# Turning the first rows unscaled and applying the spread inverse roots where the columns leave PSUM

**Profile.** The page is one execution under the profiler, slowest core; times in us unless marked ns, Lnnn a source line. Parts: engine busy times, 40 slices in busy tenths (PEclk is TensorE's granted clock), DMA queues, the critical chain, the costliest instruction groups (busy, mean ns, idle before and its releaser), DMA issues.

```text
span 1423.5 us, 16025 instructions
## 1 busy us (share of the span) xinstructions
PE 1257.0 (88%) x6660; PEld 677.1 (48%) x6660; DVE 389.8 (27%) x979; ACT 227.1 (16%) x467; POOL 66.0 (5%) x119
## 2 busy tenths in 40 slices
PE   6999999999999999989999998565699999966656
PEld 5886654445444444445565554121246666422212
DVE  1792311211211121131562232010036334210002
ACT  3022200110011001121261120000014313000001
POOL 0000000000000000000321100000013201000000
PEclk9999899999999999999999999878899999987788
DMA  8954679999999999998503279999996044899996
GB/s 269 389 213 145 236 298 416 422 422 420 422 422 420 421 422 420 422 397 333 178 24 119 89 288 422 422 421 421 420 392 251 31 148 170 344 422 421 421 422 267
DMA packets 89350, 462.63 MB, mean 325 GB/s; under 512 B 13578, under 2 KB 15804, under 8 KB 39612
## 3 DMA queue, kind: packets, MB, share of 16 engines
q1 hardware_dynamic: 88988, 460.52, 80.7%
q10 hardware_dynamic: 288, 1.05, 0.2%
HBM read 460.49 MB, written 1.05 MB: 324 GB/s over the span
## 4 chain that ended last, share of the span: by engine, by line
PE 38%; issue 34%; DMA 19%; DVE 4%; SPq 2%; ACT 2%; POOL 1%; POOLq 0%; DVEq 0%
PE psum L625 36%; DMA weight_ring<-w_up 9%; DMA weight_ring<-w_down 6%; SPq L561 2%; DMA weight_ring<-w_gate 2%; DMA moe_spare_slot<-w_down 2%; PE psum L1814 1%; PE psum L705 1%; ACT columns L755 1%; PE psum L735 1%; POOL l_head_stats L2358 1%; ACT normed_rows L2282 0%; DVE r_affinityT L2650 0%; DMA shape_constants<-constants 0%; DVE r_top L2649 0%
## 5 line engine op out<-in xcount | busy, mean ns | idle before, releaser
L625 PE MATMUL psum<-weight_ring,moe_slots 128*64 128x512 f32 (+1 forms) x1664 | 336.3, 654 | 50.9 <-DMA weight_ring<-w_up 33.3
L625 PEld LDWEIGHTS psum<-weight_ring,moe_slots 128*64 128x64 f32 (+1 forms) x1664 | 98.0, 132 | 230.6 <-issue 228.5
L625 PE MATMUL psum<-weight_ring,moe_hiddenT 128*64 128x512 f32 (+1 forms) x744 | 170.5, 646 | 25.9 <-DMA moe_spare_slot<-w_down 19.8
L625 PE MATMUL psum<-weight_ring,columns 128*128 128x512 f32 (+2 forms) x416 | 151.0, 521 | 0.7 <-ACT columns L755 0.7
L625 PE MATMUL psum<-columns,weight_ring 128*128 128x256 f32 x576 | 127.3, 382 | 2.5 <-ACT columns L755 2.5
L625 PEld LDWEIGHTS psum<-columns,weight_ring 128*128 128x128 f32 x576 | 110.3, 192 | 18.0 <-ACT columns L755 2.0
L1516 ACT ACTIVATE slots_out_high<-psum,moe_slot_weight 128x512 fp32r<-128x512 f32 x48 | 32.9, 687 | 524.9 <-PE psum L625 524.9
L1476 DVE TENSOR_TENSOR moe_gated<-moe_gated,psum 128x512 f32<-128x512 f32 x24 | 25.1, 1044 | 318.0 <-PE psum L625 318.0
L625 PEld LDWEIGHTS psum<-weight_ring,columns 128*128 128x128 f32 x416 | 76.2, 193 | 70.1 <-issue 68.0
L625 PEld LDWEIGHTS psum<-weight_ring,moe_hiddenT 128*64 128x64 f32 (+1 forms) x744 | 49.5, 132 | 117.0 <-issue 113.8
L625 PE MATMUL psum<-moe_pick,normed_rows 128*128 128x128 f32 x768 | 95.2, 285 | 4.6 <-DVE moe_pick L1444 4.6
(11 more groups left out here) (274 smaller groups left out, 1232.9 us busy)
## 6 DMA issues: line engine op xcount, KB each, us to landing
weight_ring<-w SPq DMA_DIRECT2D x155, 1024.0 KB, 17.9
weight_ring<-w_up SPq DMA_DIRECT2D x64, 1024.0 KB, 23.8
weight_ring<-w_down SPq DMA_DIRECT2D x42, 1024.0 KB, 26.5
weight_ring<-w_gate SPq DMA_DIRECT2D x40, 1024.0 KB, 26.0
weight_ring<-w_in SPq DMA_DIRECT2D x18, 1024.0 KB, 14.0
moe_spare_slot<-w SPq DMA_DIRECT2D x18, 1024.0 KB, 17.6
moe_spare_slot<-w_down SPq DMA_DIRECT2D x15, 1024.0 KB, 26.7
squares<-w SPq DMA_DIRECT2D x9, 1024.0 KB, 19.5
```

What stands on the lines that cost most here:

```text
L625: return c.pe.matmul(o, lhsT, rhs, start=start, stop=stop)
```

**Starting point.**

| what | before |
|---|---|
| time, median of three | 1425.6 us |
| time of the profiled execution | 1424.76 us |
| span of the profile | 1423.5 us |
| PE busy | 1257.0 us (88%) |
| DVE busy | 389.8 us (27%) |
| ACT busy | 227.1 us (16%) |
| POOL busy | 66.0 us (5%) |
| DMA queue q1, share of 16 engines | 80.7% |

**Task.**

```python
def rmsnorm(x, g):
    xf = x.astype(jnp.float32)
    r = lax.rsqrt(jnp.mean(xf * xf, axis=-1, keepdims=True) + EPS)
    return (xf * r).astype(x.dtype) * g

h = rmsnorm(x, norm_mix_g[l])                       # x (1, 256, 1024)
# mixer_block: first line
proj = jnp.einsum("bsd,dc->bsc", h, w_in)           # w_in (1024, 2560)
```

**Patch.** The first rows are turned as they were loaded. In the meantime the inverse roots are computed; VectorE multiplies the identity by them (one 128x128 product for each row tile), TensorE multiplies a matrix of ones by that, which puts the 256 roots on every partition in bank 7, and VectorE copies them to SBUF. VectorE then takes all four quarters out of PSUM, multiplied by the gain and by the spread roots in one instruction for each chunk. ScalarE only squares its tile.

```diff
-SCALED = [n for n in TURNED if n == ("mix", 0) or n[0] == "memory"]
+SCALED = [n for n in TURNED if n[0] == "memory"]
...
-    return (0, 1, 2, 3) if name == ("memory", 1) else (0, 2)
+    return {("memory", 1): (0, 1, 2, 3), ("mix", 0): ()}.get(name, (0, 2))
...
+def scalar_first_norm(c):
+    scalar_mean_square(c, ("mix", 0), c.x)
+    c.act.wait_ge(*c.mean_sq.of(("mix", 0)))
+    c.act.wait_ge(*c.gains_loaded)
+    c.act.wait_ge(c.eps_set, 1)
...
+def vector_first_norm(c, banks=(0, 1, 2, 3)):
+
+    vec, name = c.vec, ("mix", 0)
+    vec.wait_ge(*x_ready(c, name))
+    vector_mean_square(c, name, c.x)
+    vec.wait_ge(*c.const_loaded)
+    vec.wait_ge(*c.rstd.of(name))
+    for t in range(TT):
+        last = vec.tensor_scalar(c.row_roots[:, t, :], c.ident, c.stats[:, 2, t:t + 1], None, ALU.mult)
+    last.then_inc(c.roots, 1)
+    vec.wait_ge(*c.gains_loaded)
+    vec.wait_ge(c.roots, 2)
+    vec.tensor_copy(c.root_wide[:, :], c.psum[:, ROOT_BANK, 0:T]).then_inc(*c.v_own.next())
+    vec.wait_ge(*c.v_own.all())
+    for j in range(4):
+        vec.wait_ge(*c.turned.of(name, j))
+        for dst, src, gain in turned_columns(c, name, j, banks):
+            last = vec.scalar_tensor_tensor(out=dst, in0=src, scalar=gain, in1=c.root_wide[:, :], op0=ALU.mult, op1=ALU.mult)
+        last.then_inc(*c.cols_in_v.next(name, j))
...
+ROOT_BANK = 7
...
 def tensor_first_mixer(c):
     pe = c.pe
     pe.wait_ge(*c.const_loaded)
-    tensor_turn_rows(c, ("mix", 0), c.xr, (0, 1, 2, 3))
+    tensor_turn_raw(c, ("mix", 0), (0, 1, 2, 3))
+
+    pe.wait_ge(c.roots, 1)
+    for t in range(TT):
+        last = mm(c, c.psum[:, ROOT_BANK, t * P:(t + 1) * P], c.ones, c.row_roots[:, t, :])
+    last.then_inc(c.roots, 1)
     tensor_part(c, 3, fresh=("mix", 0))
...
     vec.memset(c.eps_col[:, :], EPS).then_inc(c.eps_set, 1)
-    vec.wait_ge(*c.const_loaded)
-    vector_norm(c, ("mix", 0))
+    vector_first_norm(c)
...
-    scalar_norm(c, ("mix", 0))
+    scalar_first_norm(c)
```

More of the change, by code:

```diff
@@ L438, in signals @@
     c.part_kept = sig("w_in_part_kept", [(p,) for p in (3, 4, 2, 0)])
+    c.roots = sem("row_roots_placed_and_spread")
     c.rows_turned1 = sem("channel_rows_turned")
@@ L849, in first_memory @@
     c.sq = c.junk[:, :, :].rearrange("p t (c n) -> p (t c) n", n=T)
+    c.row_roots = sb("row_roots", [P, TT, P], first)
+    c.root_wide = sb("row_roots_wide", [P, T], first)
     c.mean = sb("layer_mean", [P, T], first)
```

**Estimate beforehand.** TensorE's wait for squared, rooted and scaled rows was taken to bound the first 16 us; part 3 starting 2.2 to 2.3 us earlier reaches the end: 1425.6 - 2.3 = 1423.3 us, between 1421.0 and 1425.6 us.

**Effect.** The kernel needs nearly the same time, 0.24% less.

The changed kernel takes 1420.27 us, the median of seven runs (1419.86 to 1421.20); the kernel before takes 1424.58 us in seven runs of its own (1421.95 to 1426.11). The ratio is 0.9976, with a 95% interval of 0.9967 to 0.9985: 3.4 us less of 1424.6, between 2.1 and 4.7. The profiled execution took 1420.27 us with a span of 1418.9 us, against 1424.76 us with a span of 1423.5 us before.

What follows compares the result with a forecast made beforehand.

Steps and rivals of the forecast that it cites:

- The bound of the start: First 16 us: TensorE waits for the slowest scaling, ending at 12.19 us, then runs without a gap, so the gain reaches the end.
- that step: Later loads: released by TensorE's own progress, so the gain at the start should reach the end, 1423.3 us.
- The sum at the start: Constants at 7.69 us to part 3 near 13.5 us, through transposes, spreading, copy and two products: 2.2 to 2.3 us earlier.
- VectorE alone for all quarters: Part 3: VectorE makes each quarter in 0.88 us against about 3.57 us of matmuls, so it keeps ahead.
- The term that was mis-sized: Start of part 3: 2.2 to 2.3 us earlier, taken as the whole gain of 2.3 us.
- The size of the result: Whole kernel: 1423.3 us, 0.16% less; faster by over 0.2% with 0.27, within 0.2% with 0.67, slower with 0.06.
- The way to a slower result: Ahead of part 3: 1.4 us idle brings slow pace, about 2 us, shifted clock adds 2 us: 1427.5 us; slower 0.06.
- the counter-argument: Ahead of the memory pieces: a wait of 3.04 us is followed by matmuls at the full pace.

**Why the prediction was right, and where it fell short.**

**The main cause.** The first 16 transposes no longer wait for the squares, the power and the scaling of the rows. They start when the constants land, at 7.47 us instead of 12.34 us; the spreading of the roots, the copy and the first two products then put 2.44 us between the last transpose and part 3 (11.15 to 13.59 us), and part 3 starts at 13.59 us instead of 15.78 us. (0.26 us of these 2.19 us are the landing of the constants, at 7.43 us in this execution and at 7.69 us in that of the kernel before.) Up to the next wait for columns TensorE then works without a gap, so the gain is carried, and 0.46 us come on top since the slow pace no longer reaches into part 3: 2.65 us at the long stretch of 224 passes and at that wait. That this is the cause was shown by taking it back: with part 3 of the changed kernel held to 16.40 us, by making the copy of the spread roots seven times, and TensorE kept busy meanwhile with products of the constants, the stretch started at 37.81 us (37.65 us before) and the kernel took 1.0001 of the time before, all else of the change still in it.

**The bound of the start.** The prediction said that TensorE waits for the slowest scaling and then runs without a gap, so that an earlier part 3 reaches the end. Up to 83.8 us the trace shows it. For the end only the times speak: in the changed kernel and in five variants of the two kernels, whose 224 passes started between 3.23 us earlier and 2.18 us later than before, the measured difference in time holds that shift in its interval. In a sixth, with the transposes held back until the roots were there, the one profiled execution started them 2.03 us late, while ten runs took 2.4 us less (0.9 to 4.0). Further on there are stretches where the loads set the pace: from 860 to 1010 us TensorE of the kernel before was busy for 94.65 of 150 us while the DMA engines were busy throughout (share 1.01). The prediction said that TensorE's own progress releases these loads, so that the gain passes them; that step was not traced, and only the times support it.

**The sum at the start.** It had the last transpose near 11.4 us (11.15 us), the spreading at 0.7 us (0.87 us), the copy at 0.35 us (0.44 us), two products at 0.88 us (0.89 us) and part 3 near 13.5 us (13.59 us). That it came so near is partly luck. Four passes at the 0.23 us that the prediction gave for one make 0.92 us and not the 0.7 us that it added, and with the copy and the releases between the steps the way from the landing of the constants to part 3 took 6.16 us, where the prediction had about 5.8 us. The constants landed at 7.43 us in this execution instead of 7.69 us and made up for most of it.

**VectorE alone for all quarters.** It was said to keep ahead, 0.88 us a quarter against 3.57 us of matmuls. It took 3.23 us for all four, and the passes of part 3 had no gap.

**The term that was mis-sized.** The gain was put at 2.3 us, the whole of it from the earlier start of part 3. The stretch shows 2.65 us: the passes behind the start were carried over as they were, while in the kernel before the slow pace reached into part 3. Its first six passes and the first sixteen of the changed kernel were, by their records (least, median and most ns of one pass, first and last start),

```profile
L625 PE MATMUL psum<-columns,weight_ring x6: 379/437/634, 15.8 to 17.4; 128*128 128x256 f32 x6
```

```profile
L626 PE MATMUL psum<-columns,weight_ring x16: 379/379/454, 13.6 to 16.9; 128*128 128x256 f32 x16
```

The first 96 passes took 21.42 us before and 20.96 us in the changed kernel, where the slow phase is over before part 3 begins. That is 0.46 us that the sum left out. With it the forecast would have been 2.3 + 0.46 = 2.8 us, or 0.19%.

**The size of the result.** Measured are 3.4 us, 0.24%, with an interval of 2.1 to 4.7 us. It holds 2.65 us as well as 2.3 us. The measured 0.24% lies beyond the 0.2% within which the prediction put the result with a chance of 0.67; a gain above 0.2% had 0.27, and the interval, 0.15 to 0.33%, leaves open on which side the change lies. The median of 1420.27 us is 0.7 us below the lowest time given, 1421.0 us; the median of the kernel before, from which the forecast was counted, also came down by 1.0 us, from 1425.6 us in three runs to 1424.58 us in seven. What lies between 2.65 us and 3.4 us is within the scatter and was not shown to belong to the change. In the two profiled executions the lead goes on moving after the first stage, along with the granted clock. The windows of the kernel before and, under them, of the changed one, 111 to 131 and 161 to 182 us (stretch, its length, busy us and count of PE, PEld, DVE, ACT and POOL, granted clock, DMA share, GB/s), show it:

```profile
111.00:131.00 20.00, 19.46 (x79) 14.12 (x79) 5.20 (x9) 6.26 (x12) 0.00 (x0) 0.91 0.15 49
161.00:182.00 21.00, 19.72 (x103) 17.98 (x103) 10.88 (x62) 8.25 (x9) 0.70 (x1) 0.76 0.66 280
```

```profile
111.00:131.00 20.00, 19.46 (x70) 13.31 (x69) 5.22 (x9) 3.85 (x8) 0.00 (x0) 0.83 0.14 33
161.00:182.00 21.00, 19.52 (x113) 15.47 (x114) 11.22 (x65) 7.21 (x8) 0.70 (x1) 0.92 0.62 259
```

Mean clocks between 0.5 and 1 are a mixture of the two levels, 1.2 and 2.4 GHz. In the first stretch the changed kernel had less of the higher one and its lead shrank to 1.0 us (the same ScalarE copy started at 130.83 us before and at 129.81 us after); in the second it had more, and the lead stood at 3.9 us (ScalarE's first instruction on `moe_gated` started at 189.47 against 185.60 us). Movements of this size come without any gain at the start too: in the changed kernel with part 3 delayed and TensorE idle, the 224 passes started 2.18 us later than before, yet the instruction on `moe_gated` started at 188.32 us, 1.15 us earlier than before. One profiled execution therefore says nothing on a difference of 1 or 2 us at the end, and twelve runs of one program spread over 4 us and more (1418.04 to 1422.47 us for the change with VectorE's wait put back).

**The way to a slower result.** The prediction held that TensorE, idle for about 1.4 us ahead of part 3, might start it at the slow pace, and gave it little weight because a later wait of 3.04 us had been followed by full pace. The mechanism is real, as two variants showed, and the counter-argument was weak, as that wait came after a long fast stretch. In the profiled execution of the change the passes behind 1.57 us of idling were fast (20.96 us for 96). With the transposes held back until the roots were there, the idling ahead of part 3 was as long, and in the profiled execution the 96 passes took 23.96 us, 3.0 us more. With part 3 delayed and TensorE idle for 4.3 us ahead of it they took 22.82 us in the profiled execution, and 20.96 us again with TensorE kept busy. The prediction had priced this at about 2 us; it cost 3.0 and 1.9 us. The seven runs of the change lie within 1.4 us of each other, less than such a slow start cost in either variant, so it did not show there; nothing in the prediction's argument ensured that, and in this it was lucky.

**What the prediction did not see.** The change also moves VectorE's wait for the constants behind its mean square. The prediction counted the roots from the landing of the constants, as this allows, but gave the move no share of the gain. In the kernel before, that wait held the squares back, on the path to the roots:

```profile
7.71 1.23 DVE L639 CUSTOM_DVE_ANT_0 squares<-residual 128x1024 f32<-128x1024 f32 x1 [6.84 <-DMA shape_constants<-constants]
```

In the changed kernel they start at 5.80 us. Moving it alone, with rows scaled ahead of the turning as before, gave 2.00 us of the 2.65 us at the stretch and 0.9980 (0.9970 to 0.9991) of the time. In the changed kernel the same wait is worth nothing: put back, it left the time at 0.9978 (0.9967 to 0.9989), because the roots at 10.47 us are still early enough. So most of this gain was to be had without the diagonal, the two matmuls and the copy. The turning of unscaled rows gives 0.65 us more in these profiles, 0.27 us of it by constants that landed at 7.43 us instead of 7.70 us; the times (0.9976 and 0.9980) do not resolve this difference. GpSimd too waits for constants that its power does not read: with VectorE's wait moved, the power started at 7.82 us, though the mean squares were ready at 7.46 us. Moving this wait as well was not tried.

**What to carry to other kernels.**

Before a path is rebuilt, ask of each step on it whether its waits name what it reads: here one wait for data that the step did not use cost 2.00 us, three quarters of what the rebuilt path gained at the same place. Two changes that shorten the same path are alternatives, so test each alone and each taken out of the whole, as the second tells what is still needed. Where a product is held up by a norm, the unscaled turning hides the norm's own chain, but pays for it with what must still follow (here 2.44 us between the last transpose and the product), and it opens an idle stretch on TensorE just where its pace is about to rise.

**What the runs showed of the hardware.**

The first passes on TensorE run at half pace: 128x128 transposes 0.213 us apart against 0.109 us once it is fast (16 in 3.65 us against 2.24 us, the first three of which were still slow), passes of 256 columns 0.427 us against 0.216 us. The granted clock gives 1.00 for this stretch, the 2.4 GHz level, so there the pace has to be read from the starts and not from the clock. The Trainium skill's "TensorE: Matmul & The Clock Gate" (Part 1) says that the array runs at 1.2 GHz at first and at 2.4 GHz later, and that the number of slow matmuls of one kernel differs between runs; the traces agree on the factor of two and on the scatter, with the fast pace setting in 4.5 us after TensorE's first work in the kernel before, 3.5 us with VectorE's wait moved, 2.8 us with that wait put back into the changed kernel, 5.3 us with five products of the constants ahead of the old transposes, and 5.8 us in the changed kernel with part 3 delayed and TensorE kept busy. In these traces an idle stretch in this phase went with a later rise. With part 3 delayed and TensorE busy meanwhile the pace rose at 13.3 us, with TensorE idle only at 20.3 us. It was not always so: with 1.57 us of idling ahead of part 3 the pace was fast from 13.6 us on in the changed kernel, and rose at 21.4 us in the one with the transposes held back until the roots were there. Transposes alone can bring the rise: in the changed kernel with VectorE's wait put back it came at 10.5 us, amid the 16 transposes with which TensorE began at 7.67 us. The slow passes behind the delay were, by their records,

```profile
L626 PE MATMUL psum<-columns,weight_ring x8: 634/634/767, 16.6 to 19.7; 128*128 128x256 f32 x8
```

for the change delayed with TensorE idle (least, median and most ns of one pass, first and last start), and

```profile
L626 PE MATMUL psum<-columns,weight_ring x17: 379/379/454, 16.4 to 19.9; 128*128 128x256 f32 x17
```

for the same delay with TensorE busy. Seventeen passes fit where eight did. In this pair of traces, work of no use on TensorE while it waited was worth 1.86 us in the first 96 passes (22.82 against 20.96 us).
